# Rotary embedding: halves exchanged by on-chip transfers in place of permutation products

## The chip, the cores and the metric

The kernel runs on 1 core of one Trainium2 chip. The metric is the time of one execution on the device in microseconds (us). TensorE multiplies, VectorE and ScalarE work on tiles, GpSimd does small work on tiles and issues transfers, SyncE issues the weight loads.

## What is computed

Two blocks of a transformer in fp32 over 256 tokens of width 1024. The place of the change is the second block: in its second layer, queries and a key that the layers share are rotated by position (16 query heads of width 64, 4 key heads), and a sliding-window attention with sinks follows.

```python
def rotary(x, pos):
    half = HEAD_DIM // 2
    inv_freq = ROPE_THETA ** (-jnp.arange(half, dtype=jnp.float32) / half)
    ang = pos.astype(jnp.float32)[:, None] * inv_freq[None, :]
    cos = jnp.cos(ang)[None, :, None, :]
    sin = jnp.sin(ang)[None, :, None, :]
    x1, x2 = xf[..., :half], xf[..., half:]
    return jnp.concatenate([x1 * cos - x2 * sin, x2 * cos + x1 * sin], axis=-1).astype(x.dtype)
...
        else:
            j = layer - N_A_LAYERS
            q = rotary((hn @ swa_w_q[j]).reshape(B, S, SWA_Q_HEADS, HEAD_DIM), pos)
            o = sliding_window_sink_attention(q, k_shared, v_shared, swa_sinks[j])
            h = h + o.reshape(B, S, SWA_Q_HEADS * HEAD_DIM) @ swa_w_o[j]
        h = h + FFN_RES_SCALE * swiglu(rms_norm(h, ffn2_norm[layer]), ffn2_w_in[layer], ffn2_w_out[layer])
        if layer == N_A_LAYERS - 1:
            kv = (rms_norm(h, kv_norm) @ kv_w).reshape(B, S, 2, SWA_KV_HEADS, HEAD_DIM)
            k_shared = rotary(kv[:, :, 0], pos)
            v_shared = kv[:, :, 1]
```

## The kernel before

Every product is computed to fp32 accuracy out of two parts of each operand: ScalarE rounds a weight chunk of 128x2048 elements from `raw` to `w_hi` (`hi`, L749), VectorE takes the rest as `w_lo` (`lo`, L1384), and TensorE multiplies high by high, high by low and low by high. SyncE loads the chunks (1 MB each, L552) into a ring of three as `lo` gives a buffer free. Each engine has its own program, written out by hand in the order of the list `net`; semaphores tie them together. No scheduler moves anything: what stands first on an engine runs first.

Queries and keys lie transposed: features on the 128 partitions (two heads of 64), tokens along the row. A chunk is 256 features, so 128 x 512 elements. Rotation needs for each feature d of a head the feature d + 32 or d - 32, which lies on another partition. Before the change TensorE fetches it: `rope_` on TensorE (L2873) multiplies the chunk with the 128x128 table `turn_c`, a permutation with the sign in it, into a bank of the PSUM tile `Y`. VectorE's `rope_` then multiplies that bank with the sine table (L1993 for queries, L1997 for keys), and adds the cosine part (L1998); the cosine part of the queries is made by GpSimd (`times_cos`, L684), that of the keys by VectorE (L1996).

Five such products exist. One is for the keys: `rope_keys`, at the beginning of the swiglu that follows `kv_cols`, between its first and its second front product. Four are for the query chunks 0 to 3, in the stage `swa`. The stage handles 16 heads in 8 pairs, each with scores on TensorE (`pair_scores`, L2664), maxima on VectorE (L1857), exponentials on ScalarE (L1163), reciprocals on VectorE (L1866), scaling on GpSimd (L631), transposes on TensorE (`turns`, L2677), a copy out on VectorE (`probs_out`, L1874), and the context on TensorE (`pair_context`, L2685), which ScalarE (L1107) and VectorE (L1796) split into two parts for the output product (L2374). The products of the query chunks 2 and 3 (L2263) are interleaved with the first pairs. Chunk c is copied out of PSUM by ScalarE (`query`, L1176 for chunks 2 and 3), and pairs 2c and 2c + 1 need it rotated. The waits that matter here on TensorE are those of `turn`, `pair_scores` and `pair_context`:

```python
pe.wait_ge(rotated, at.rot + p // 2 + 1)          # pair_scores(p)
...
pe.wait_ge(probs_copied, at.head + 2 * p + 2)     # pair_context(p)
```

The keys, once rotated, are copied by GpSimd into `kdup` (L665), which `swa` uses some 190 us later.

Of the kernel before, what the change touches and what calls it, by code (L numbers as in the profile page):

```python
# [52 lines left out]
def constants():  # L53

    i = np.arange(P)
    t = {}
    t["ident"] = np.eye(P)

    t["after"] = (i[:, None] > i[None, :])
    t["upto"] = (i[:, None] <= i[None, :])  # L60
    span, pair = [], []
    for m in LEVELS:
        half = (i // m) % 2
        mid = (i // (2 * m)) * 2 * m + m - 1
        tau, tok = i[:, None], i[None, :]
        right = (half[None, :] == 1) & (tau > mid[None, :]) & (tau <= tok)
        left = (half[None, :] == 0) & (tau > tok) & (tau <= mid[None, :])
        span.append(right | left)
        same = (i[:, None] // (2 * m)) == (i[None, :] // (2 * m))
        pair.append(same & (half[:, None] == 0) & (half[None, :] == 1))  # L70
    t["span"] = np.concatenate(span, 1)
    t["pair"] = np.concatenate(pair, 1)
    tok = np.arange(S)
    pool = []
    for w in POOL_WINDOWS:
        for b in range(TB):
            tau = b * P + i[:, None]
            inside = (tau <= tok[None, :]) & (tau > tok[None, :] - w)
            count = np.minimum(tok + 1, w).astype(np.float32)[None, :]
            pool.append(inside / count - (tau == tok[None, :]))  # L80
    t["pool"] = np.concatenate(pool, 1)
    q = tok.reshape(TB, P)
    swa = []
    for b in range(TB):
        qq = q[b][:, None]
        kk = tok[None, :]
        seen = slice(0, (b + 1) * P)
        swa.append(np.where((qq - kk >= 0) & (qq - kk < 128), 0.0, NEG)[:, seen])
    t["swa"] = np.concatenate(swa, 1)
    t["strict"] = (i[:, None] < i[None, :])  # L90
    half = 32
    freq = np.float32(10000.0) ** (-np.arange(half, dtype=np.float32) / np.float32(half))
    ang = tok.astype(np.float32)[None, :] * freq[:, None].astype(np.float32)
    t["cos"] = np.tile(np.cos(ang), (4, 1))
    t["sin"] = np.tile(np.sin(ang), (4, 1))
    turn = np.zeros((P, P))
    for d in range(P):
        if d % 64 < half:
            turn[d + half, d] = -1.0
        else:  # L100
            turn[d - half, d] = 1.0
    t["turn"] = turn
    t["suffix"] = -1.0 * (i[:, None] >= i[None, :])
    t["minus"] = -np.ones((P, P))
    return {k: np.ascontiguousarray(v, dtype=np.float32) for k, v in t.items()}


def build(nc, a, out):
# [15 lines left out]
    with ctx:  # L124
# [167 lines left out]

        turned, rotated = sem("turned"), sem("rotated")
        by_cos = sem("by_cos")
        kdup_in, sinks_put = sem("kdup_in"), sem("sinks_put")

        unseen_ready = sem("unseen_ready")
# [208 lines left out]
        def key_banks(i):  # L506

            return Y[:, 2 * i:2 * i + 2, :]

        def first_halves(at):  # L510

            return 8 if at.added == att_added[1] else 0
# [105 lines left out]
        def _(pool):  # L618
# [15 lines left out]
            for s, at in before:  # L634
# [20 lines left out]
                elif s[0] == "kv_cols":  # L655
                    pool.wait_ge(x_ready, at.x)
                    for to, src in ((rope[:, 0, :], a["cos"]), (rope[:, 1, :], a["sin"]), (turn_c, a["turn"]),
                                    (mask, a["swa"]),
                                    (sinks[:, 0:16], a["swa_sinks_2"][0].partition_broadcast(P))):
                        pool.dma_start(to, src).then_inc(swa_in, 16)  # L660
                elif s[0] == "swa":
                    pool.wait_ge(rotated, at.rot)
                    for row in range(2):
# [64 lines left out]
        def _(act):  # L728
# [438 lines left out]
            def swa(to, at):  # L1167
                n = at.chunk

                def query(c):  # L1170

                    act.wait_ge(chunk_done, n + c + 1)
                    if c < 2:
                        nc.scalar.activation(to[c], key_banks(c)[:, :, 0:S], ACT.Copy).then_inc(half_copied, 1)
                    else:
                        nc.scalar.activation(to[c], tiles(part_bank(c), 2), ACT.Copy).then_inc(cols_copied, 1)  # L1176

                hi(n + 2)
                query(0)
# [189 lines left out]
        def _(dve):  # L1369
# [340 lines left out]
                for j in range(1 + 3 * REL_TURNS, N_REL - 1):  # L1710
                    two(j)

            def swiglu(at, roots):
                n = at.chunk

                def units(j, t=None):
# [60 lines left out]
                    lo(b + 2, t)  # L1777

                three(0)
                with nc.vector.Fori(0, GLU_TURNS) as t:  # L1780
                    for j in range(1, 3):
                        three(j, t)
# [201 lines left out]

            def rope_(t, c, done, bank=None):

                turned_to = Y[:, c if bank is None else bank, :]
                cos, sin = (rope[:, i:i + 1, :].broadcast_to([P, 2, S]) for i in range(2))
                dve.wait_ge(turned, done + c + 1)
                if c >= 1:  # L1990
                    dve.wait_ge(rotated, done + c)
                if t is qT:
                    again(V.tensor_tensor(tiles(rot[1], 2), tiles(turned_to, 2), sin, ALU.mult))  # L1993
                    dve.wait_ge(by_cos, c + 1)
                else:
                    V.tensor_tensor(tiles(rot[0], 2), halves(t, c), cos, ALU.mult)  # L1996
                    again(V.tensor_tensor(tiles(rot[1], 2), tiles(turned_to, 2), sin, ALU.mult))  # L1997
                V.tensor_tensor(halves(t, c), tiles(rot[0], 2), tiles(rot[1], 2), ALU.add).then_inc(rotated, 1)  # L1998

            def key_added(to, at):  # L2000

# [122 lines left out]
            V.memset(first_rows[0:P - 1, :], 0.0).then_inc(first_rows_cleared, 1)  # L2124
            for i, (s, at) in enumerate(before):
                if s == ("norm", "same"):
                    rope_keys(at)
                elif s == ("norm", "ahead"):
                    (last, last_at) = before[i - 1]
                    if lagging(i):  # L2130
# [23 lines left out]
                elif s[0] == "relu_ff":  # L2154
                    relu_ff(at, before[i - 1][1] if lagging(i - 1) else None)
                elif s[0] == "swiglu":
                    swiglu(at, before[i - 1][1] if lagging(i - 1) else None)
                elif s[0] == "swa":
                    swa(at)
                elif s[0] == "att":  # L2160
# [6 lines left out]
        def _(pe):  # L2167
# [370 lines left out]
            def swiglu(at, same, final, lag):  # L2538
# [20 lines left out]
                    pe.wait_ge(cols_copied, at.copied)  # L2559
                front_part(n, h, l, 0, Y[:, 0, :], split, range(3))  # L2560
                if same:
                    rope_keys(at)
                front_part(n + 1, h, l, 0, Y[:, 1, :], split, (0, 2))
                if not same:
                    turn_block(1, at.xn, C)
# [11 lines left out]
                    spread_roots(lag)  # L2577
                front_turn(at)
                pair_chunk(n + 3, hl, 1)
                if at.rot > 0:  # L2580
                    pe.wait_ge(rotated, at.rot)
                if lag is not None:
                    pe.wait_ge(spread_copied, roots_of(lag))
                down(0)
# [105 lines left out]
            def swa(at):  # L2690
# [9 lines left out]

                def turn(c):

                    if c < 2:
                        pe.wait_ge(cols_added, at.added + c + 1)
                    else:
                        pe.wait_ge(cols_copied, at.copied + c - 1)
                    rope_(qT, c, c % 2)

                def pair_scores(p):

# [16 lines left out]
                def part_rows(r, b):  # L2727

                    if r == 0:
                        if b == 0:  # L2730
                            pe.wait_ge(rotated, at.rot + 4)
                        else:
                            pe.wait_ge(ctx_lo, at.ctx + 5)
                    pe.wait_ge(ctx_lo, at.ctx + 2 * r + 2)
# [19 lines left out]
                query(3, 0)  # L2754
                turns(0, at)
                pair_scores(3)
                turn(2)
                turns(1, at)
                query(3, 1)
                pair_context(0)  # L2760
                pair_scores(4)
                turns(2, at)
                pair_context(1)
                turn(3)
                pair_context(2)
                pair_scores(5)
                turns(3, at)
# [48 lines left out]
            def att(kind, specs, at):  # L2816
# [50 lines left out]
                for b in range(TB):  # L2867
                    for r in (2, 3):
                        att_rows(r, [b])

            def rope_(t, c, bank):

                mm(Y[:, bank, :], turn_c, halves(t, c), start=True, stop=True).then_inc(turned, 1)  # L2873

            def rope_keys(at):
                pe.wait_ge(cols_added, at.added)
                pe.wait_ge(swa_in, 16 * 5)
                rope_(kT, 0, 2)

            def kv_cols_(at):  # L2880

# [193 lines left out]
```

## Time and profile before

| | |
|---|---|
| median of 3 runs | 1768.75 us (1768.62 to 1769.47) |
| span of the profiled execution | 1766.7 us |
| median above that span | 2.05 us |
| TensorE busy | 1751.5 us, 99% |
| VectorE busy | 1209.9 us, 68% |
| ScalarE busy | 860.2 us, 49% |
| GpSimd busy | 70.8 us, 4% |

The span runs from the first to the last instruction of one profiled execution; the page gives no time of its own for that execution outside the span, so it is set beside the median. Engines are PE (TensorE's matmuls), PEld (its weight loads), DVE (VectorE), ACT (ScalarE), POOL (GpSimd) and SP (SyncE); a q behind the name is the engine's queue, where waits and issues of DMAs are. Matmul ends are modelled and overlap the next, so starts tell more than durations.

### The profile page before, as it was taken

The numbers are of one execution on the slowest core, as the hardware profiler recorded it, in microseconds if no ns is written. First come the engines' busy times: TensorE is split into PE (matmuls) and PEld (weight loads), VectorE is DVE, ScalarE is ACT, GpSimd is POOL, SyncE is SP. The second block draws the span as 40 slices with busy tenths as digits, with TensorE's granted clock in tenths as the row PEclk, the third lists the DMA queues.
The fourth block names the chain that finished last, engine by engine and source line by source line (L and its number), as shares of the span: only waits on it lengthen the run. The fifth ranks groups of instructions, "written<-read, shape, count | busy, mean of one in ns | idle before, by whom it ended". The sixth has DMA issues, their size and how long they took to land. (4 is left out here: it accounts for less than half of the span.)

```text
span 1766.7 us, 24775 instructions
## 1 busy us (share of the span) xinstructions
PE 1751.5 (99%) x9851; PEld 1508.6 (85%) x9851; DVE 1209.9 (68%) x1280; ACT 860.2 (49%) x1063; POOL 70.8 (4%) x115
## 2 busy tenths in 40 slices
PE   9999999999999999999999999999999999999998
PEld 7988888888888888888888888888888888888887
DVE  7775575557566576667777766766686667876665
ACT  7545464446555464446333466533453334653343
POOL 1000000000120000000000000000010000310000
PEclk9999999999999999999999999999999999999999
DMA  9526355555656355555655543556556555245652
GB/s 311 192 95 215 120 191 191 190 192 185 197 168 208 130 178 190 190 190 180 214 171 191 195 162 123 177 190 203 179 188 205 188 190 190 96 161 197 197 183 95
DMA packets 215522, 318.40 MB, mean 180 GB/s; under 512 B 5650, under 2 KB 175778, under 8 KB 215443
## 3 DMA queue, kind: packets, MB, share of 16 engines
q1 hardware_dynamic: 210370, 300.70, 50.9%
q0 software_dynamic: 4928, 16.33, 2.9%
q8 instruction: 56, 0.92, 0.2%
q10 hardware_dynamic: 144, 0.26, 0.0%
q14 instruction: 24, 0.19, 0.0%
HBM read 315.70 MB, written 1.05 MB: 179 GB/s over the span
## 5 line engine op out<-in xcount | busy, mean ns | idle before, releaser
L1384 DVE TENSOR_TENSOR w_lo<-raw,w_hi 128x2048 fp32r<-128x2048 f32 x275 | 629.2, 2289 | 267.7 <-ACT w_hi L749 266.9
L749 ACT ACTIVATE w_hi<-raw 128x2048 fp32r<-128x2048 f32 x282 | 538.5, 1911 | 255.5 <-PE Y L2374 160.1
L2210 PE MATMUL C<-at_hl,w_hi 128*128 128x512 f32 x1424 | 339.0, 390 | 0.0
L2210 PEld LDWEIGHTS C<-at_hl,w_hi 128*128 128x128 f32 x1424 | 264.9, 188 | 53.4
L2374 PE MATMUL Y<-w_hi,hid_h 128*128 128x512 f32 x692 | 215.6, 393 | 0.9 <-DVE hid_l L1796 0.5
L2374 PE MATMUL Y<-w_lo,hid_h 128*128 128x512 f32 x692 | 213.8, 390 | 0.0
L2374 PE MATMUL Y<-w_hi,hid_l 128*128 128x512 f32 x692 | 213.4, 390 | 0.0
L2214 PEld LDWEIGHTS C<-at_hl,w_lo 128*128 128x128 f32 x1424 | 183.0, 191 | 7.2
L2214 PE MATMUL C<-at_hl,w_lo 128*128 128x256 f32 x1424 | 185.2, 283 | 0.0
L2374 PEld LDWEIGHTS Y<-w_lo,hid_h 128*128 128x128 f32 x692 | 129.9, 188 | 28.0
L2374 PEld LDWEIGHTS Y<-w_hi,hid_l 128*128 128x128 f32 x692 | 129.9, 188 | 27.8
L2374 PEld LDWEIGHTS Y<-w_hi,hid_h 128*128 128x128 f32 x692 | 124.1, 189 | 23.0 <-DVE hid_l L1796 0.9
L1060 ACT ACTIVATE arena<-arena 128x512 f32<-128x512 f32 x40 | 25.3, 632 | 200.4 <-DVE arena L1753 147.3
L2210 PE MATMUL C<-mem_hl,w_hi 128*128 128x512 f32 x320 | 76.2, 390 | 0.0
L2210 PEld LDWEIGHTS C<-mem_hl,w_hi 128*128 128x128 f32 x320 | 59.4, 188 | 11.9
L2276 PE MATMUL Y<-at_hl,w_hi 128*128 128x512 f32 x256 | 64.8, 395 | 0.0
L1753 DVE TENSOR_REDUCE arena<-C 128x512 f32<-128x1024 f32 x30 | 36.7, 1224 | 38.8 <-PE C L2214 38.8
L2374 PE MATMUL Y<-w_hi,at_hl 128*128 128x512 f32 x208 | 57.6, 391 | 0.0
L998 ACT ACTIVATE arena<-arena 128x512 f32<-128x512 f32 x28 | 17.7, 632 | 76.2 <-DVE arena L1663 75.8
L2276 PEld LDWEIGHTS Y<-at_hl,w_hi 128*128 128x128 f32 x256 | 46.1, 189 | 8.7 <-issue 0.3
L1666 DVE TENSOR_TENSOR hid_l<-arena,hid_h 128x512 fp32r<-128x512 f32 x28 | 19.4, 692 | 43.4 <-ACT hid_h L999 43.4
L1720 DVE TENSOR_REDUCE arena<-C 128x512 f32<-128x1024 f32 x40 | 48.7, 1217 | 0.0
(401 smaller groups left out, 2296.8 us busy)
## 6 DMA issues: line engine op xcount, KB each, us to landing
raw<-in_ffn_w_in SPq DMA_DIRECT2D x88, 1024.0 KB, 5.1
raw<-in_w_ff SPq DMA_DIRECT2D x64, 1024.0 KB, 5.4
raw<-in_ffn_w_out SPq DMA_DIRECT2D x44, 1024.0 KB, 5.0
raw<-in_w_mem_kv SPq DMA_DIRECT2D x16, 1024.0 KB, 5.6
raw<-in_w_qkv SPq DMA_DIRECT2D x12, 1024.0 KB, 5.3
raw<-in_sb_w_qkv SPq DMA_DIRECT2D x12, 1024.0 KB, 5.2
raw<-in_w_in_ab SPq DMA_DIRECT2D x8, 1024.0 KB, 10.5
raw<-in_w_mem_q SPq DMA_DIRECT2D x8, 1024.0 KB, 5.1
```

The source lines that it names most:

```text
L749: nc.scalar.activation(w_hi[:, n % RING, :], raw[:, n % RAW, :], ACT.Copy).then_inc(hi_split, 1)
L998: nc.scalar.activation(full[j % 3], relu[j % 3], ACT.Square)
L1060: nc.scalar.activation(relu[j % 2], total[0], ACT.Silu).then_inc(cols_copied, 1)
L1384: V.tensor_tensor(w_lo[:, n % RING, :], raw[:, n % RAW, :], w_hi[:, n % RING, :].bitcast(f32), ALU.subtract).then_inc(lo_split, 1)
L1666: V.tensor_tensor(hid_l[:, j % 3, :], full[j % 3], hid_h[:, j % 3, :].bitcast(f32), ALU.subtract).then_inc(hid_lo, 1)
L1720: V.reduce_sum(tiles(total[1], 2), halves_of(1), X).then_inc(up_summed, 1)
L1753: V.reduce_sum(tiles(total[0], 2), halves_of(0), X).then_inc(gate_summed, 1)
L2210: mm(tiles(C[:, 2 * pair + i, :], 2), wh[:, k, i * P:(i + 1) * P], hl[:, k, :, :], start=k == 0, stop=False)
L2214: last = mm(C[:, 2 * pair + i, S:2 * S], wl[:, k, i * P:(i + 1) * P], hl[:, k, 0, :], start=False, stop=k == KT - 1)
L2276: mm(tiles(banks[i], 2), wh[:, k, i * P:(i + 1) * P], hl[:, k, :, :], start=k == 0, stop=False)
L2374: last = mm(Y[:, 2 * b + half, :], still[:, part], moving[:, k, half * 512:(half + 1) * 512], start=first and k == 0 and j == 0, stop=end ...
```

## The change

The partner half is fetched in another way in three of the five cases. For the keys, GpSimd issues four DMAs, each of 32 partitions x 512 elements, which write the exchanged quarters of `kT` into `rot[1]`; VectorE multiplies these in place with the sine table. VectorE's rotation of the keys moves from behind `kv_cols` to behind the first `three(0)` of the swiglu. For the query chunks 2 and 3, ScalarE waits for its own copy of the chunk and then issues four such DMAs into a free part of `xn`. The query chunks 0 and 1 are still turned by a product. The sign moves from the permutation into the sine table. TensorE loses the products with the keys and with the chunks 2 and 3, and some waits on `rotated` that kept banks of `Y` from being overwritten.

```diff
-    t["sin"] = np.tile(np.sin(ang), (4, 1))
+    t["sin"] = np.tile(np.concatenate([-np.sin(ang), np.sin(ang)], 0), (2, 1))
...
+        def other_half(t, c, q):
+
+            first = 32 * (q + 1 - 2 * (q % 2))
+            return halves(t, c)[first:first + 32, :, :].rearrange("p a b -> p (a b)")
+
+        def swapped(c):
+
+            return xn[:, 0, (c - 2) * 512:(c - 1) * 512]
...
+                    pool.wait_ge(cols_added, at.added + 1)
+                    for q in range(4):
+                        pool.dma_start(rot[1][32 * q:32 * q + 32, :], other_half(kT, 0, q)).then_inc(keys_swapped, 16)
...
                         nc.scalar.activation(to[c], tiles(part_bank(c), 2), ACT.Copy).then_inc(cols_copied, 1)
+                        act.wait_ge(cols_copied, at.copied + c - 1)
+                        for q in range(4):
+                            act.dma_start(swapped(c)[32 * q:32 * q + 32, :], other_half(qT, c, q)).then_inc(queries_swapped[c - 2], 16)
...
                 three(0)
+                if keys:
+                    rope_keys(at)
...
-                turned_to = Y[:, c if bank is None else bank, :]
                 cos, sin = (rope[:, i:i + 1, :].broadcast_to([P, 2, S]) for i in range(2))
-                dve.wait_ge(turned, done + c + 1)
+                by_sin = swapped(c) if t is qT and c >= 2 else rot[1]
+                if t is kT:
+                    dve.wait_ge(keys_swapped, 64)
+                    V.tensor_tensor(tiles(rot[0], 2), halves(t, c), cos, ALU.mult)
+                    other = rot[1]
+                elif c >= 2:
+                    dve.wait_ge(queries_swapped[c - 2], 64)
+                    other = swapped(c)
+                else:
+                    dve.wait_ge(turned, c + 1)
+                    other = Y[:, bank, :]
                 if c >= 1:
                     dve.wait_ge(rotated, done + c)
+                again(V.tensor_tensor(tiles(by_sin, 2), tiles(other, 2), sin, ALU.mult))
                 if t is qT:
-                    again(V.tensor_tensor(tiles(rot[1], 2), tiles(turned_to, 2), sin, ALU.mult))
                     dve.wait_ge(by_cos, c + 1)
-                else:
-                    V.tensor_tensor(tiles(rot[0], 2), halves(t, c), cos, ALU.mult)
-                    again(V.tensor_tensor(tiles(rot[1], 2), tiles(turned_to, 2), sin, ALU.mult))
-                V.tensor_tensor(halves(t, c), tiles(rot[0], 2), tiles(rot[1], 2), ALU.add).then_inc(rotated, 1)
+                V.tensor_tensor(halves(t, c), tiles(rot[0], 2), tiles(by_sin, 2), ALU.add).then_inc(rotated, 1)
...
                 if same:
-                    rope_keys(at)
+                    pe.wait_ge(cols_added, at.added)
...
-                if at.rot > 0:
-                    pe.wait_ge(rotated, at.rot)
...
                         if b == 0:
-                            pe.wait_ge(rotated, at.rot + 4)
+                            pe.wait_ge(cols_copied, at.copied + 2)
...
                 pair_scores(3)
-                turn(2)
                 turns(1, at)
...
                 pair_context(1)
-                turn(3)
                 pair_context(2)
```

Line numbers of the kernel with the change are higher by some 10 to 25 behind its first new functions. On TensorE, in `swa`, the rows around the fourth chunk's product (L2873) before: L2685 are contexts, L2664 scores, L2677 transposes.

```order
L2685 MATMUL Y<-arena 64x256 x2
L2685 MATMUL Y<-arena 64x128 x2
L2873 MATMUL Y<-arena 128x512
L2685 MATMUL Y<-arena 64x256 x2
L2685 MATMUL Y<-arena 64x128 x2
```

With the change (L2708 are the contexts) only the contexts of pairs 1 and 2 stand there.

```order
L2708 MATMUL Y<-arena 64x256 x2
L2708 MATMUL Y<-arena 64x128 x2
L2708 MATMUL Y<-arena 64x256 x2
L2708 MATMUL Y<-arena 64x128 x2
L2687 MATMUL C<-arena 128x128 x2
```

The product is gone and nothing took its place; the same holds for the third chunk's product between `pair_scores(3)` and `turns(1)`. On ScalarE, in `swa`, this stands around the copy of the fourth query chunk (L1190 the copy, L1177 exponentials, L1121 a context's high part) with the change.

```order
L1177 ACTIVATE arena<-arena 128x257
L1190 ACTIVATE arena<-Y 128x512
L1193 DMA xn<-arena 32x512 x4
L1121 ACTIVATE hid_h<-Y 128x256
L1177 ACTIVATE arena<-arena 128x129
```

Before, L1107 (now L1121) followed L1176 (now L1190) directly; now four DMA issues and a wait for the copy stand between them. On VectorE, from the end of `kv_cols` into the swiglu, before (L2008 to L1998 are the keys' rotation, L1384 low parts):

```order
L2003 TENSOR_TENSOR arena<-Y,arena 128x512
L1384 TENSOR_TENSOR w_lo<-raw,w_hi 128x2048
L2008 TENSOR_SCALAR arena<-arena 128x16
L1996 TENSOR_TENSOR arena<-arena 128x512
L1997 TENSOR_TENSOR arena<-Y,arena 128x512
L1998 TENSOR_TENSOR arena<-arena 128x512
L1384 TENSOR_TENSOR w_lo<-raw,w_hi 128x2048 x2
L1738 TENSOR_TENSOR arena<-Y,arena 128x512
```

With the change, at the place where the rotation stands now (L1401 are the low parts, L1746 ends `units(1)`):

```order
L1746 TENSOR_TENSOR hid_l<-arena,hid_h 128x512
L1401 TENSOR_TENSOR w_lo<-raw,w_hi 128x2048
L2033 TENSOR_SCALAR arena<-arena 128x16
L2010 TENSOR_TENSOR arena<-arena 128x512
L2020 TENSOR_TENSOR arena<-arena 128x512
L2023 TENSOR_TENSOR arena<-arena 128x512
```

The four instructions moved behind the third low part of the swiglu's first group, just ahead of its loop.

## Rows read from the trace of the kernel before

**Rows 1.** The page's first part: busy time, share of the span, instructions.
```profile
span 1766.7 us, 24775 instructions
PE 1751.5 (99%) x9851; PEld 1508.6 (85%) x9851; DVE 1209.9 (68%) x1280; ACT 860.2 (49%) x1063; POOL 70.8 (4%) x115
```

**Rows 2.** Windows: length, busy of PE, PEld, DVE, ACT, POOL, clock, DMA share, GB/s.
```profile
1314.00:1330.00 16.00, 16.00 (x128) 15.39 (x128) 10.66 (x12) 8.75 (x10) 2.43 (x4) 1.00 0.68 209
1526.00:1543.00 17.00, 17.00 (x135) 12.93 (x135) 13.99 (x46) 11.44 (x33) 11.66 (x15) 1.00 0.21 76
...
1536.50:1541.50 5.00, 5.00 (x44) 2.94 (x42) 3.83 (x13) 3.45 (x12) 3.17 (x5) 1.00 0.00 0
```

**Rows 3.** Timeline of TensorE, keys' product: start, length, engine, line, operation.
```profile
1318.68 1.12 PE L2187 MATMUL Y<-w_hi,mem_hl 128*128 128x256 f32 x8
...
1319.65 1.02 PE L2873 MATMUL Y<-arena 128*128 128x512 f32 x2
...
1322.42 1.12 PE L2187 MATMUL Y<-w_lo,mem_hl 128*128 128x256 f32 x8
```

**Rows 4.** Timeline of TensorE and its weight loads behind the products of chunks 2, 3.
```profile
1532.17 0.78 PEld L2677 LDWEIGHTS C<-ident,arena 128*128 128x128 f32 x6 [0.47 <-POOL arena L631]
...
1532.37 0.82 PE L2677 MATMUL C<-ident,arena 128*128 128x128 f32 x6
...
1540.30 0.63 PEld L2685 LDWEIGHTS Y<-arena 128*64 128x64 f32 x8 [0.76 <-DVE arena L1874]
```

**Rows 5.** Timeline of VectorE, swa stage, around the third and fourth chunk.
```profile
1532.87 0.17 DVE L1866 RECIPROCAL arena<-arena 128x4 f32<-128x4 f32 x1
...
1537.34 0.42 DVE L1796 TENSOR_TENSOR hid_l<-Y,hid_h 128x256 fp32r<-128x256 f32 x1 [1.71 <-ACT hid_h L1107]
...
1539.09 1.01 DVE L1874 COPY arena<-C 128x384 f32<-128x384 f32 x2
1540.41 0.69 DVE L1993 TENSOR_TENSOR arena<-Y,arena 128x512 f32<-128x512 f32 x1 [0.30 <-PE Y L2873]
```

**Rows 6.** Timeline of VectorE: the keys' rotation, and its later place.
```profile
1320.53 0.16 DVE L2008 TENSOR_SCALAR arena<-arena 128x16 f32<-128x16 f32 x1
...
1322.03 0.69 DVE L1998 TENSOR_TENSOR arena<-arena 128x512 f32<-128x512 f32 x1
...
1348.33 2.29 DVE L1384 TENSOR_TENSOR w_lo<-raw,w_hi 128x2048 fp32r<-128x2048 f32 x1 [1.46 <-ACT w_hi L749]
1352.01 1.22 DVE L1753 TENSOR_REDUCE arena<-C 128x512 f32<-128x1024 f32 x1 [1.40 <-PE C L2214]
```

**Rows 7.** GpSimd's issues of the kdup copy, and their landing (line L665).
```profile
1323.02 2.43 POOL L665 DMA_DIRECT2D arena<-arena  x4 [15.37 <-DVE arena L1998]
...
DMA to landing us min/median/max: 3.7/3.7/4.2
```

**Rows 8.** Timeline of queues: an issue on ScalarE's, two on SyncE's.
```profile
1763.57 0.40 ACTq L802 DMA_DIRECT2D out<-xn  x1
...
1.17 0.84 SPq L563 DMA_DIRECT2D x<-in_x  x2
```

**Rows 9.** Timeline of ScalarE around the copies of chunks 2 and 3.
```profile
1526.13 0.57 ACT L1176 ACTIVATE arena<-Y 128x512 f32<-128x512 f32 x1
1527.79 0.41 ACT L1163 ACTIVATE arena<-arena 128x129 f32<-128x129 f32 x1 [1.09 <-DVE arena L1857]
...
1536.09 0.60 ACT L1176 ACTIVATE arena<-Y 128x512 f32<-128x512 f32 x1 [1.82 <-PE Y L2263]
1536.92 0.38 ACT L1107 ACTIVATE hid_h<-Y 128x256 fp32r<-128x256 f32 x1 [0.24 <-PE Y L2685]
```

**Rows 10.** DMA issues: count, KB each, median us from issue to landing.
```profile
raw<-in_ffn_w_in SPq DMA_DIRECT2D x88, 1024.0 KB, 5.1
...
arena<-in_pool POOLq DMA_DIRECT2D x2, 512.0 KB, 7.8
...
out<-xn ACTq DMA_DIRECT2D x1, 256.0 KB, 2.6
```

More of the change, by code:

```diff
@@ L98, in constants @@
         if d % 64 < half:
-            turn[d + half, d] = -1.0
+            turn[d + half, d] = 1.0
         else:
@@ L294, in build @@
         by_cos = sem("by_cos")
+        keys_swapped = sem("keys_swapped")
+        queries_swapped = [sem(f"queries_swapped{c}") for c in (2, 3)]
         kdup_in, sinks_put = sem("kdup_in"), sem("sinks_put")
@@ L1711, in relu_ff, with swiglu @@
                     two(j)
-            def swiglu(at, roots):
+            def swiglu(at, roots, keys):
                 n = at.chunk
@@ L2126, in _ @@
                 if s == ("norm", "same"):
-                    rope_keys(at)
+                    continue
                 elif s == ("norm", "ahead"):
@@ L2156, in _ @@
                 elif s[0] == "swiglu":
-                    swiglu(at, before[i - 1][1] if lagging(i - 1) else None)
+                    swiglu(at, before[i - 1][1] if lagging(i - 1) else None, net[i - 1] == ("norm", "same"))
                 elif s[0] == "swa":
@@ L2561, in swiglu @@
                 if same:
-                    rope_keys(at)
+                    pe.wait_ge(cols_added, at.added)
                 front_part(n + 1, h, l, 0, Y[:, 1, :], split, (0, 2))
@@ L2701, in turn @@
                 def turn(c):
[L2703 to L2707, printed above, removed]
+                    if c == 0:
+                        pe.wait_ge(swa_in, 16 * 5)
+                    pe.wait_ge(cols_added, at.added + c + 1)
+                    mm(Y[:, c, :], turn_c, halves(qT, c), start=True, stop=True).then_inc(turned, 1)
                 def pair_scores(p):
@@ L2869, in att @@
                         att_rows(r, [b])
[L2871 to L2878, printed above, removed]
             def kv_cols_(at):
```

## The prediction

> **What bounds the kernel now.** I read the page first. TensorE is busy 1751.5 of 1766.7 us [rows 1], so time can come only out of TensorE's own queue, or be lost by making it wait. The change touches two short stretches, so the next view is the busy time by window [rows 2]. In 1314 to 1330 us (the end of kv_cols and the start of the swiglu behind it, where the keys are rotated) TensorE is busy 16.00 of 16.00 us. In 1526 to 1543 us (the swa stage, third and fourth query chunk) it is busy 17.00 of 17.00, at a granted clock of 1.00, the upper level of 2.4 GHz. But a matmul's end is modelled, so "busy" does not prove that nothing was waited for. The idle notes of the weight loads tell the two stretches apart. In the first there is no such note around the product, and its price can be read from starts alone: eight products start at 1318.68 and end their slot 0.96 us later at 1319.64; the sixteen behind the turning product take 1.92 and end at 1322.42, where the next row starts, so they began in effect at 1320.50. One turning product takes 0.86 us [rows 3]. In the second stretch two weight loads show idle time. The load for the turns of pair 1, right behind the third chunk's product, starts at 1532.17 after 0.47 us idle that GpSimd's scaling ended, and its first transpose starts at 1532.37. The load for the context of pair 2, right behind the fourth chunk's product, starts at 1540.30 after 0.76 us idle that VectorE's copy L1874 ended, and this copy ran to 1539.09 + 1.01 = 1540.10 [rows 4, 5]. So the two removed query products stand in time that TensorE would have spent waiting anyway.
>
> **Keys: what is removed.** One product on TensorE, 0.86 us of a gapless stretch [rows 2, 3]: -0.86, if nothing behind it binds. On VectorE the four rotation instructions leave the place where they ran from 1320.53 to 1322.03 + 0.69 = 1322.72, 2.1 to 2.2 us, and stand after the swiglu's first three chunks. There VectorE has been idle 1.46 us when the low part L1384 starts at 1348.33, and is idle 1.40 again before the sum L1753 at 1352.01 [rows 6]. The rotation overfills the first gap by 2.2 - 1.46 = 0.7 us and the second one takes that in: cost nothing. Without this cover it would be 0.7 us. What is late next is one low part, by 0.7 us, and with it the load that waits for its buffer; neither is at the path's end. The swap is issued by GpSimd's queue as four DMAs. Their nearest row is the kdup copy, four DMAs from on-chip memory to on-chip memory, 2.43 us of issuing and 3.7 to 4.2 us to landing [rows 7]. They would land by about 1318.4 + 2.4 + 4.2 = 1325, 20 us before VectorE asks. Queued behind them on GpSimd are the next gain load and the kdup copies; the latter move from 1323.02 to about 1348, for a use at 1517. Bounds for the keys: -0.86 to -0.16; taken -0.86.
>
> **Queries: what is removed.** Two products. The third chunk's: the transposes behind it could not load weights before 1532.17, so at most 1532.37 - 1532.17 less a start, about 0.1, is won, not 0.86. The fourth chunk's: the context behind it waits for the copy that ends at 1540.10 and could not start before 1540.30, where it does start: nothing of its own [rows 4, 5]. So -0.1 of a nominal -1.72.
>
> **Queries: what is added.** ScalarE copies the chunk (L1176), waits for its own copy, and then issues four DMAs before it may go on. No row shows this exact thing. The nearest rows are one issue on ScalarE's own queue, 0.40 us, and two on SyncE's back to back, 0.84 us [rows 8]. Four times 0.40 to 0.42 is 1.6 to 1.7; the four pieces are smaller than those, so I take 1.6 us. Bounds: nothing, if ScalarE's queue passes them on at once, and 2.4 us, what four issues took on GpSimd's queue for the kdup copy [rows 7]; that is nearest in kind, an on-chip copy in four pieces, but on another engine.
> Third chunk: the copy ends at 1526.13 + 0.57 = 1526.70 and ScalarE is then idle 1.09 us until 1527.79. Four issues end at 1528.3, the exponentials are 0.5 us late, and the reciprocal that needs them runs at 1532.87, over 2 us later: hidden [rows 5, 9].
> Fourth chunk: the copy starts at 1536.09 (0.1 earlier with the above) and ends 0.60 later; the next thing on ScalarE is the context copy L1107 at 1536.92 [rows 9]. With four issues ahead of it, it starts at 1536.6 + 1.6 = 1538.2 or a little more, 1.3 to 1.4 us late. VectorE's in-order queue stands behind this copy: L1796 at 1537.34, the maxima of pair 4, then the copy L1874 at 1539.09, which releases TensorE's context of pair 2 [rows 5]. There is no idle time between these three, so the lateness passes whole: L1874 ends near 1541.45 and TensorE starts near 1541.65, not 1540.30. That is +1.35, with the -0.1 inside it. Behind it TensorE's rows, the maxima and the contexts follow each other in the same chain, and there is no slack that would give it back.
>
> **The landing.** The fourth swap's last DMA is issued at about 1537.9. The nearest rows: 2.6 us for a quarter megabyte on ScalarE's queue, 3.7 to 4.2 for the on-chip copy of GpSimd, and 5.1 for a megabyte on SyncE's [rows 7, 10]. In 1536.5 to 1541.5 us the DMA share is 0.00, so no other transfer stands before it [rows 2]. At 2.6 it lands at 1540.5, before VectorE, held up as above, reaches the rotation at about 1541.5: hidden. At 4.2 it lands at 1542.1 and costs 0.6; at 5.1, 1.5. If that cover were gone, the whole 2.6 us would stand on VectorE. The sine product now reads on-chip memory where it read PSUM; both forms take 0.69 us (L1998, two on-chip operands, against L1993 [rows 5, 6]): nothing.
>
> **Sum.** -0.86 + 1.35 = +0.5 us on the profiled execution: span 1766.7 to 1767.2. The median of the runs is 1768.75, 2.05 us above this span, and I keep that distance: 1769.25 us, forecast 1769.2. A difference under 0.2%, 3.5 us, cannot be told from none.
>
> By the Trainium skill, "DMA: Bandwidth & Descriptors", section "Anatomy of one DMA", a sequencer needs about 50 ns to dispatch a DMA. That sentence is about GpSimd's path; if it held for ScalarE, four issues would be an estimated 0.2 us and the sum would be about -0.9 us. The rows at 0.40 and 0.84 speak against it.
>
> **Rivals.**
> 1. The issues are nearly free on ScalarE. Then the context copy is not late (four issues in the 0.23 us between copy and context copy), the two query products still give only 0.1, and the keys give 0.86: -1.0, 1767.8 us. For it: the queue's row may show descriptor work beside the engine. Against it: two issues on one queue stand 0.42 apart. Chance 0.17.
> 2. The removed products count in full, 3 x 0.86 = 2.6 us: 1766.2. Only if the waits at 1532.17 and 1540.30 were shadows of the products and not of their releasers; but the idle notes name a releaser at both, and the copy ends only 0.20 us before the second start [rows 4, 5]. Chance 0.05.
> 3. The fourth swap lands late and VectorE stands at the rotation. From 3.6 us after the last issue each further us costs one, up to 5.1: +0.5 + 1.5 = +2.0, 1770.8 us. For it: the only on-chip copy took 3.7 to 4.2, and small pieces of 32 partitions are unmeasured. Chance 0.15.
> 4. The other side, slower by more than 0.2%: the same wait, once a landing takes over 3.6 + 3.0 = 6.6 us. At the 7.8 us of the loads of the pool tables [rows 10], the worst row near this size, it is +0.5 + 4.2 = +4.7, 1773.5 us. Against it: DMA share 0.00 in the window. Chance 0.05.
> 5. The keys' gain is eaten (VectorE's overfilled gap reaches TensorE, 0.7): +1.2, 1769.95. Chance 0.05.
> The forecast itself (a group of issues holds ScalarE 1.2 to 2.4 us, landings hidden) has 0.53; its own range is 1768.8 to 1770.0.
>
> **How the numbers follow.** Rival 2 lies below the range, rival 4 above; with edges of 1767.3 and 1771.1 about 0.12 is left out. Slower by over 0.2% is rival 4 and a piece of slow issues with a late landing: 0.06. Faster by over 0.2% needs more than all three products: 0.03. The rest, 0.91, is within.
>
> **What would show it.** The keys' product gone, and all that TensorE does behind it 0.86 us earlier. Between the fourth chunk's copy and the next ScalarE instruction some 1.6 us, and four queue rows of 0.35 to 0.42 there. TensorE's context of pair 2 with an idle note of over 1 us ended by L1874's successor. VectorE without a note of idle time before the rotations of chunks 3 and 4 that a DMA ended. The swa stage longer by 1.2 to 1.4 us, the stage of the keys shorter by 0.86. Wrong would be: ScalarE going on within 0.3 us of the copy, or the rotation of the fourth chunk waiting for its swap.

## The result

The change makes the kernel slower, by a little: 1771.33 us median of 21 runs (1769.70 to 1772.66) against 1769.01 us (1768.54 to 1769.73) of the kernel before, ratio 1.0012 with a 95% interval of 1.0006 to 1.0017 (the ratio is the recorded one; that of the two medians is 1.0013). That is within the 0.2% that I had named as the least one can tell, but with 21 runs of each the interval lies clear of 1, and the median is 0.2 us above my range. The times of the changed kernel also fall into two groups with nothing between them: six from 1769.70 to 1769.98 and fourteen from 1771.12 to 1771.55, and one at 1772.66. Those of before lie in one group. The profiled execution is one of the second group (1771.31 us, span 1769.5, 1.8 us around it).

The page of the kernel with the change, first part. TensorE's busy time fell by 1.3 us while the span grew by 2.8 [rows 1]:

```profile
span 1769.5 us, 24775 instructions
PE 1750.2 (99%) x9845; PEld 1508.5 (85%) x9845; DVE 1210.3 (68%) x1280; ACT 860.0 (49%) x1063; POOL 73.5 (4%) x119
```

**The keys.** The timeline of TensorE in the changed kernel, around the place of the removed product:

```profile
1316.95 1.12 PE L2212 MATMUL Y<-w_hi,mem_hl 128*128 128x256 f32 x8
1317.91 1.12 PE L2212 MATMUL Y<-w_lo,mem_hl 128*128 128x256 f32 x8
1318.87 3.04 PE L2212 MATMUL Y<-w_hi,mem_hl 128*128 128x256 f32 x24
1321.75 1.12 PE L2212 MATMUL Y<-w_lo,mem_hl 128*128 128x256 f32 x8
```

The eight products ahead of the place start at 1318.87 here (the first eight of the 24 in the third row) and at 1318.68 before, 0.19 later; the eight behind it at 1321.75 against 1322.42, 0.67 earlier [rows 3]. The difference is the 0.86 us of the sum. The timeline of VectorE where the keys' rotation stands now:

```profile
1346.12 0.17 DVE L2033 TENSOR_SCALAR arena<-arena 128x16 f32<-128x16 f32 x1
1346.20 0.69 DVE L2010 TENSOR_TENSOR arena<-arena 128x512 f32<-128x512 f32 x1
1346.80 0.69 DVE L2020 TENSOR_TENSOR arena<-arena 128x512 f32<-128x512 f32 x1
1347.52 0.69 DVE L2023 TENSOR_TENSOR arena<-arena 128x512 f32<-128x512 f32 x1
1348.13 2.29 DVE L1401 TENSOR_TENSOR w_lo<-raw,w_hi 128x2048 fp32r<-128x2048 f32 x1
1351.35 1.23 DVE L1770 TENSOR_REDUCE arena<-C 128x512 f32<-128x1024 f32 x1 [0.93 <-PE C L2239]
```

The gap ahead of the low part is gone, and the one ahead of the sum has shrunk from 1.40 to 0.93 us [rows 6]: VectorE absorbed the rotation.

**The queries.** The timeline of ScalarE and its queue around the copy of the fourth chunk (L1190), which answers to [rows 9]:

```profile
1535.29 0.60 ACT L1190 ACTIVATE arena<-Y 128x512 f32<-128x512 f32 x1 [1.15 <-PE Y L2288]
1535.91 2.44 ACTq L1193 DMA_DIRECT2D xn<-arena  x4
1538.40 0.38 ACT L1121 ACTIVATE hid_h<-Y 128x256 fp32r<-128x256 f32 x1 [2.52 <-issue]
```

The context copy follows the chunk's copy by 3.11 us instead of 0.83. The note "2.52 <-issue" names what held it: ScalarE's own queue. The view of line L1193 gives the price of one issue (514/610/613 are the least, median and greatest of eight, in ns) and the landing:

```profile
L1193 ACTq DMA_DIRECT2D xn<-arena x8: 514/610/613, 1526.1 to 1537.7; - x8
...
DMA to landing us min/median/max: 2.0/2.0/2.1
```

Then VectorE, in order, and TensorE's context of pair 2 behind it, which answer to [rows 4, 5]:

```profile
1538.82 0.43 DVE L1815 TENSOR_TENSOR hid_l<-Y,hid_h 128x256 fp32r<-128x256 f32 x1 [3.39 <-ACT hid_h L1121]
...
1540.51 1.01 DVE L1893 COPY arena<-C 128x384 f32<-128x384 f32 x2
1541.44 0.68 DVE L2020 TENSOR_TENSOR xn<-xn,arena 128x512 f32<-128x512 f32 x1
```

```profile
1541.58 1.19 PE L2708 MATMUL Y<-arena 128*64 128x256 f32 x8 [3.07 <-DVE arena L1893]
1542.70 1.66 PE L2687 MATMUL C<-arena 64*128 64x128 f32 x8
1544.28 1.40 PE L2700 MATMUL C<-ident,arena 128*128 128x128 f32 x6
1545.43 0.71 PE L2399 MATMUL Y<-w_hi,hid_h 128*128 128x512 f32 x2
```

Two things are to be seen. The context starts at 1541.58 after 3.07 us idle. And the three groups from there to the first output product take 1545.43 - 1541.58 = 3.85 us, where they took 2.29 before; the profile shows no wait of TensorE between them. The rows of before, from the context of pair 2 to the first output product:

```profile
1540.30 0.87 PE L2685 MATMUL Y<-arena 128*64 128x256 f32 x8
...
1542.59 0.71 PE L2374 MATMUL Y<-w_hi,hid_h 128*128 128x512 f32 x2
```

The windows of the changed kernel say why; the third number from the end is the granted clock:

```profile
1534.00:1541.50 7.50, 4.51 (x41) 3.17 (x39) 4.11 (x16) 2.59 (x11) 4.28 (x5) 1.00 0.20 53
1541.50:1545.70 4.20, 4.12 (x23) 2.94 (x24) 3.05 (x12) 3.16 (x8) 1.83 (x3) 0.59 0.00 0
1545.70:1552.00 6.30, 6.14 (x42) 4.09 (x41) 5.19 (x16) 3.26 (x15) 0.19 (x1) 1.00 0.00 0
```

Behind the idle stretch the clock was granted at 0.59 on the mean, and then at 1.00, 2.4 GHz, again. Shorter windows show the two levels apart:

```profile
1541.50:1541.80 0.30, 0.23 (x2) 0.20 (x4) 0.30 (x2) 0.30 (x3) 0.00 (x0) 1.00 0.00 0
1542.00:1545.40 3.40, 3.40 (x21) 2.30 (x16) 2.25 (x11) 2.36 (x4) 1.78 (x3) 0.50 0.00 0
1545.40:1545.70 0.30, 0.30 (x3) 0.30 (x3) 0.30 (x3) 0.30 (x3) 0.00 (x0) 1.00 0.00 0
```

In the idle stretch itself, and when TensorE goes on at 1541.58, the clock is still granted in full. It falls to 0.50, 1.2 GHz, about 0.4 us later, when TensorE is busy again, and is back in full at 1545.4.

### The profile page after: what moved, and what is told of

Same layout as the page of the kernel before. It is cut to its first block and busy times, and to the rows that moved or that the text cites. A ratio compares the mean times of both kernels' runs of the same rounds, so it can differ in the third digit from the quotient of the medians.

```text
span 1769.5 us, 24775 instructions
## 1 busy us (share of the span) xinstructions
PE 1750.2 (99%) x9845; PEld 1508.5 (85%) x9845; DVE 1210.3 (68%) x1280; ACT 860.0 (49%) x1063; POOL 73.5 (4%) x119
## 5 line engine op out<-in xcount | busy, mean ns | idle before, releaser
L1401 DVE TENSOR_TENSOR w_lo<-raw,w_hi 128x2048 fp32r<-128x2048 f32 x275 | 629.3, 2290 | 266.1 <-ACT w_hi L763 265.8
```

The source lines that it names most:

```text
L1401: V.tensor_tensor(w_lo[:, n % RING, :], raw[:, n % RAW, :], w_hi[:, n % RING, :].bitcast(f32), ALU.subtract).then_inc(lo_split, 1)
```

## The experiments

The theory after these rows: four issues hold ScalarE 2.5 us, this makes the context of pair 2 about 2 us late, and behind the idle time TensorE's clock falls, for 1.6 us more. Rivals: the landing, VectorE's on-chip operand, the moved rotation of the keys, the third chunk's issues. The runs come in two batches, beside 33 runs of the kernel before each (medians 1768.76 and 1768.75). All ratios have intervals of about 0.0009 on either side, 1.6 us, so only `idle_issues` is clear of 1 by its interval; the differences of the others are read from medians and their narrow groups of times, and from the rows, and small ones between runs of different batches are no more than a hint. `keys_only`, `idle_issues`, `sync_swap` and `filled` are the first batch, the other four the second.

**keys_only.** The queries' part is undone, the keys' part stays.

```diff
...
-                        act.wait_ge(cols_copied, at.copied + c - 1)
-                        for q in range(4):
-                            act.dma_start(swapped(c)[32 * q:32 * q + 32, :], other_half(qT, c, q)).then_inc(queries_swapped[c - 2], 16)
...
                 pair_scores(3)
+                turn(2)
                 turns(1, at)
...
                 pair_context(1)
+                turn(3)
                 pair_context(2)
...
```

> Only the keys are exchanged by transfers; the query chunks 2 and 3 are turned by products as before. Theory (ScalarE's issues in the swa stage cost all that was lost, the keys' part gives its product back): 0.86 us less than before, near 1768.1. Rival (the keys' part costs too, by VectorE's rotation standing in the swiglu): 1769.0 or more.

Measured: 1767.89 us (1767.74 to 1768.75, 11 runs), ratio 0.9995 (0.9986 to 1.0004); 0.87 below the before of its batch. That is the keys' term, 0.86, as near as medians can tell, and nothing of the loss is there.

**chunk2_swap.** Only the fourth chunk is turned by a product again; the third keeps ScalarE's four DMAs.

```diff
+                        if c == 3:
+                            return
                         act.wait_ge(cols_copied, at.copied + c - 1)
...
                 pair_context(1)
+                turn(3)
                 pair_context(2)
...
```

> The changed kernel with the fourth query chunk turned by a product as before; the third is still exchanged by ScalarE's four DMAs. Theory: the third chunk's issues are hidden behind ScalarE's wait for the maxima, all of the loss sits at the fourth chunk: keys 0.86 plus 0.1 gained, 1767.8, one group of times. Rival (each group of issues costs half): 1769.5.

Measured: 1767.63 us (1767.50 to 1768.08, 11 runs), ratio 0.9994 (0.9985 to 1.0003); 1.12 below before. It is not slower than `keys_only` but 0.26 us faster by the medians of two batches (0.08 by the profiled executions, 1767.72 and 1767.80), so the third chunk's issues are hidden, though they too take 2.53 us, and its exchange is worth a little at most. The timeline of ScalarE in this run shows what hides them: the exponentials start at 1528.78, late by the issues, yet the reciprocal that needs them starts only at 1532.28.

```profile
1525.54 0.57 ACT L1190 ACTIVATE arena<-Y 128x512 f32<-128x512 f32 x1
1526.15 2.53 ACTq L1195 DMA_DIRECT2D xn<-arena  x4
1528.78 0.41 ACT L1177 ACTIVATE arena<-arena 128x129 f32<-128x129 f32 x1 [2.66 <-DVE arena L1878]
```

The last row is a trap: its note names VectorE, but the queue's four issues fill the time from 1526.15 to 1528.68. The whole loss, 1771.33 less about 1767.6, is the fourth chunk's.

**idle_issues.** The suspected cost alone, added to the kernel before.

```diff
...
                         nc.scalar.activation(to[c], tiles(part_bank(c), 2), ACT.Copy).then_inc(cols_copied, 1)
+                        if c == 3:
+                            act.wait_ge(cols_copied, at.copied + c - 1)
+                            for q in range(4):
+                                act.dma_start(xn[32 * q:32 * q + 32, 0, 0:512],
+                                              kT[32 * (q + 1 - 2 * (q % 2)):32 * (q + 2 - 2 * (q % 2)), 0:2, :].rearrange("p a b -> p (a b)")).then_inc(idle_moved, 16)
...
+                if t is qT and c == 3:
+                    dve.wait_ge(idle_moved, 64)
```

> The kernel before, in which ScalarE also issues four DMAs of 32 x 512 elements behind its copy of the fourth query chunk; they copy parts of the keys to a place that nobody reads, and VectorE waits for them before the sum of that chunk. Theory (the issues themselves cost, about 0.61 us each): the context of pair 2 starts 2.1 to 2.3 us later than before, 1771.2; if TensorE's clock also falls behind the idle time, which is shorter here since the product is still there, up to 1772.9. Rival (the loss came from the landing or from VectorE's reading on-chip data): no more than 0.3 us above before.

Measured: 1772.45 us median, ratio 1.0015 (1.0006 to 1.0024), in two groups: five runs at 1770.69 to 1771.13 and six at 1772.45 to 1773.07. The lower group is 2.2 us above before, as the issues alone would have it. The upper one is 4.0 above; by the spans it is 3.7, as three of its six executions spent 0.3 to 0.8 us more outside their span. The profiled execution is of the upper group (1773.07 us). The row of ScalarE's queue in it, the timeline of TensorE from the fourth chunk's product (L2881) on, and a window:

```profile
1536.76 2.52 ACTq L1181 DMA_DIRECT2D xn<-arena  x4
```

```profile
1539.29 1.12 PE L2881 MATMUL Y<-arena 128*128 128x512 f32 x2
1542.51 1.40 PE L2693 MATMUL Y<-arena 128*64 128x256 f32 x8 [2.10 <-DVE arena L1880]
```

```profile
1543.00:1547.00 4.00, 4.00 (x25) 2.75 (x22) 2.64 (x13) 2.76 (x6) 1.70 (x3) 0.61 0.00 0
```

The context starts 2.21 us later than before (1542.51 against 1540.30 [rows 4]), and again the clock is 0.61 behind it. Nobody reads what these DMAs move, VectorE's sum has its operands where they always were, and VectorE's timeline has no wait for a DMA: the issues suffice for the whole loss.

**idle_two and idle_one.** The same with two DMAs of 64 partitions, and with one of 128.

```diff
-                            for q in range(4):
-                                act.dma_start(xn[32 * q:32 * q + 32, 0, 0:512],
+                            for q in range(2):
+                                act.dma_start(xn[64 * q:64 * q + 64, 0, 0:512],
...
```

> As the run with four unused transfers behind the fourth chunk's copy, but two of 64 x 512 elements. If an issue costs ScalarE 0.61 us whatever its size, the two take 1.2 us, the context copy is 1.0 us late, and the time is 1769.8 without a clock drop. Rival (the price goes by the bytes or rows): 2.4 us in all and 1770.8 to 1772.5 as with four.

> As before with one unused transfer of 128 x 512 elements. Price by the issue: 0.61 us, context copy 0.4 us late, 1769.2. Price by bytes or rows: 2.4 us, 1770.8 to 1772.5. If on-chip copies are as cheap to issue as the weight loads, 0.4 us and 1768.9.

Measured: 1769.53 us (1769.21 to 1770.35, 10 runs) and 1768.92 us (1768.71 to 1769.54, 10 runs), ratios 1.0004 (0.9995 to 1.0014) and 1.0002 (0.9992 to 1.0011), with nothing like the gap of `idle_issues` between their times. The queue's rows, of idle_two and then of idle_one:

```profile
1536.83 1.18 ACTq L1181 DMA_DIRECT2D xn<-arena  x2
```

```profile
1536.76 0.53 ACTq L1180 DMA_DIRECT2D xn<-arena  x1
```

All three kernels move the same 256 KB. One issue holds the queue 0.53 us, two 1.18, four 2.52 (`idle_issues`): the price on this queue goes by the number of DMAs and hardly by their size. The times are 0.3 us lower than expected by the issue. The context copy was late as expected (0.37 us in `idle_one`, 1.02 in `idle_two`), but TensorE's context only by 0.16 and 0.81, counted from the context of pair 1, since before the change the fourth product held it back by 0.14 (see the part on the prediction). So the time of `idle_one` is what I had expected of an issue as cheap as a weight load's, but its row, 0.53 us, is not. In `idle_two` TensorE's context of pair 2 starts 0.93 us later than before (0.12 of it stood already in the rows ahead), after 0.75 us idle, and the rows behind it run at the full clock (granted 1.00 in 1541.2 to 1545.0):

```profile
1541.23 0.87 PE L2693 MATMUL Y<-arena 128*64 128x256 f32 x8 [0.75 <-DVE arena L1880]
1542.04 0.93 PE L2672 MATMUL C<-arena 64*128 64x128 f32 x8
```

**filled.** The changed kernel with ten products of zeros (`FILL = 10`) in the stall.

```diff
                 pair_context(1)
+                pe.wait_ge(cols_copied, at.copied + 2)
+                for _ in range(FILL):
+                    mm(Y[:, 1, :], zeros[:, 0:P], zeros[:], start=True, stop=True)
                 pair_context(2)
```

> The changed kernel with ten products of zeros (128x512) on TensorE in the stall before the context of pair 2; their result is overwritten. Theory (1.6 to 1.8 us of the loss is the clock that falls to half behind 3.3 us of idleness): the context of pair 2 still starts late, but runs at the full clock, 1769.7 in nearly all executions and not 1771.4. Rival (the rows behind the stall are slow for another reason): 1771.3, and the granted clock has nothing to do with it.

Measured: 1769.69 us (1769.52 to 1770.13, 11 runs), ratio 1.0004 (0.9995 to 1.0013), one group. It is the lower group of the changed kernel; the upper one is gone. Its timeline of TensorE, where nine of the ten products have a record:

```profile
1539.01 2.11 PE L2788 MATMUL Y<-zeros 128*128 128x512 bf16 x9 [0.16 <-issue]
1541.92 0.87 PE L2709 MATMUL Y<-arena 128*64 128x256 f32 x8 [0.80 <-DVE arena L1894]
1542.72 0.93 PE L2688 MATMUL C<-arena 64*128 64x128 f32 x8
1543.58 0.87 PE L2701 MATMUL C<-ident,arena 128*128 128x128 f32 x6
1544.20 0.71 PE L2400 MATMUL Y<-w_hi,hid_h 128*128 128x512 f32 x2
```

The context starts just as late (3.94 us behind the context of pair 1 in both), but the stretch to the first output product takes 2.28 us instead of 3.85. TensorE did nothing useful in the stall and the kernel is 1.6 us faster for it by the medians (1.4 if each is set against the before of its own batch): that is the clock's share. The 0.80 us of idle time that were left did not bring the clock down.

**sync_swap.** The eight DMAs of the queries are issued by SyncE, each group behind the load ahead of it.

```diff
                         load(row(s[2], 0, r), (n + 4 + r) % RAW, n + 4 + r)
+                        if r >= 2:
+                            sp.wait_ge(cols_copied, at.copied + r - 1)
+                            for q in range(4):
+                                sp.dma_start(swapped(r)[32 * q:32 * q + 32, :], other_half(qT, r, q)).then_inc(queries_swapped[r - 2], 16)
...
-                        act.wait_ge(cols_copied, at.copied + c - 1)
-                        for q in range(4):
-                            act.dma_start(swapped(c)[32 * q:32 * q + 32, :], other_half(qT, c, q)).then_inc(queries_swapped[c - 2], 16)
```

> The changed kernel with the queries' eight DMAs issued by SyncE in place of ScalarE, between its weight loads. Theory: ScalarE goes on at once, the context of pair 2 waits as long as it did before the change (about 0.1 us less), no clock drop; keys 0.86 plus 0.1 us gained: 1768.0. Rival (the landing or the added on-chip operand costs): 1769.5 or more, with VectorE idle before the rotation of the fourth chunk.

Measured: 1767.52 us (1767.38 to 1767.78, 11 runs), ratio 0.9992 (0.9983 to 1.0001), one group. It is 1.24 us below before and the fastest of all; every one of its runs is below every one of the 33 runs of before, though the interval of the ratio still takes in 1. The timelines of SyncE, VectorE and TensorE in it:

```profile
1535.72 2.41 SPq L596 DMA_DIRECT2D xn<-arena  x4
```

```profile
1538.11 1.01 DVE L1894 COPY arena<-C 128x384 f32<-128x384 f32 x2
1539.58 0.70 DVE L2021 TENSOR_TENSOR xn<-xn,arena 128x512 f32<-128x512 f32 x1 [0.46 <-DMA xn<-arena]
```

```profile
1539.18 0.87 PE L2709 MATMUL Y<-arena 128*64 128x256 f32 x8 [0.85 <-DVE arena L1894]
...
1545.53 0.87 PE L2709 MATMUL Y<-arena 128*64 128x256 f32 x8 [0.22 <-DVE arena L1894]
```

The issues are as long on SyncE, but nothing waits behind them there. VectorE does wait for the landing, 0.46 us, and little of it reaches TensorE: the context of pair 3 (1545.53) now waits 0.22 us for VectorE, where before the change its row has no wait.

**late_issue.** ScalarE still issues, but for the fourth chunk behind the context copy.

```diff
...
                 query(3)
                 contexts(0, at, "swa")
+                swap(3)
                 exps("swa", 4, at)
```

> The changed kernel with ScalarE's four issues for the fourth chunk behind the context copy of pair 0, not ahead of it. Theory: the context copy is on time, so the context of pair 2 starts as early as before and the clock stays; but the exponentials of pair 4 are about 1 us late and the swap lands near the same time less the shift, so that VectorE waits about 1.2 us for it before the rotation, and the context of pair 3 is late by this: 1768.8 to 1769.2, one group of times. Rival (the order does not matter, the sum of ScalarE's work does): 1769.8 and 1771.4 as with the change.

Measured: 1767.87 us (1767.69 to 1769.35, 11 runs), ratio 0.9996 (0.9987 to 1.0005). The rival is out, and so is my number, which was 1 us too high. The timelines of ScalarE and VectorE:

```profile
1535.99 0.38 ACT L1121 ACTIVATE hid_h<-Y 128x256 fp32r<-128x256 f32 x1 [0.24 <-PE Y L2714]
1535.99 2.44 ACTq L1198 DMA_DIRECT2D xn<-arena  x4
```

```profile
1539.90 0.69 DVE L2026 TENSOR_TENSOR xn<-xn,arena 128x512 f32<-128x512 f32 x1 [0.72 <-DMA xn<-arena]
```

The queue began with the issues at 1535.99, while the context copy ran, so the wait on VectorE was 0.72 us and not 1.2; and most of those 0.72 us were absorbed behind it: TensorE waits 0.23 us for VectorE ahead of the context of pair 3. The eleven times are not one narrow group: nine lie at 1767.69 to 1768.17, and the highest, 1769.35, has a granted clock of 0.998 where the others have 0.999 or 1.000. Moving the issues behind one instruction took all but 0.35 us of their cost away, by the median of `sync_swap`.

## Why the prediction was wrong

**The keys' term** (-0.86) was right: 0.86 in the trace, 0.87 in `keys_only`. Rival 5 is out.

**The queries' removed products.** I took -0.1 of a nominal 1.72. In the trace of the change the transposes of pair 1 start 1532.37 - 1531.50 = 0.87 us earlier than before, where the keys had brought 0.67: 0.20 gained; `chunk2_swap` less `keys_only` is 0.26 by the medians, 0.08 by the profiled executions. Their weight load in the changed kernel still waits for GpSimd, now for 1.08 us instead of 0.47 [rows 4]:

```profile
1531.50 0.64 PEld L2700 LDWEIGHTS C<-ident,arena 128*128 128x128 f32 x6 [1.08 <-POOL arena L642]
```

The fourth product I took at nothing of its own. It held the context of pair 2 back by 0.14 us: before the change this context starts 1.21 us behind the start of VectorE's copy (1540.30 - 1539.09 [rows 4, 5]), in `sync_swap` 1.07 behind it (1539.18 - 1538.11), and in `idle_one`, where the copy is late and the product still there, also 1.07. So the term was right in kind and by about 0.2 too small; `sync_swap`, in which nearly nothing of the loss is left, gives 1.24 us for all three products, not 2.6. Rival 2 is out.

**The added issues: the first step that failed.** I followed the right path, from ScalarE's context copy through VectorE's queue to TensorE's context of pair 2, and mis-sized its first term: "I take 1.6 us". Four issues took 2.44 to 2.53. I had the value as a bound, 2.43 us of the kdup copy on GpSimd's queue [rows 7], and set it aside for two rows of another kind, a store of 0.40 and two loads of 0.84 [rows 8]. The sign that I had named, queue rows of 0.35 to 0.42, did not come: they are 0.51 to 0.61. The kdup row was the only one of an on-chip copy in four pieces, and it was within 0.1 us. With it my own formula gives a context late by 2.1 to 2.2 us and 1770.05 us in all; the lower group of the runs lies at 1769.7 to 1770.0. Rival 1, free issues, is out.

The same goes for the estimate from the Trainium skill, "DMA: Bandwidth & Descriptors", section "Anatomy of one DMA", where a dispatch is put at about 50 ns for GpSimd's path. The rows here do not bear it out as the price of an issue: they are ten times that, 0.51 to 0.61 us on ScalarE's queue and 0.50 on GpSimd's.

**The second step that failed, a term that is missing.** The working put TensorE's clock at nothing, without a reason: it never asked what the clock does when TensorE has stood still. It read the granted clock of 1.00 in 1526 to 1543 us [rows 2] and took it along into a kernel in which TensorE is idle 3.07 us there. The clock's fall costs 3.85 - 2.29 = 1.6 us in the profiled execution, much the same as the distance of the two groups (1.5 between their medians) and as what `filled` takes away. It makes the median 1771.33 and not about 1769.8. It took both steps to leave the range: the issues alone give the lower group, which is within it, and the forecast of 1769.25 with 1.6 for the clock would have been 1770.85, within it too.

**The landing.** 2.0 to 2.1 us against the 2.6 taken; hidden in the changed kernel, as forecast, but only since the issues had made VectorE late. Rivals 3 and 4 are out. "There is no slack that would give it back" was wrong in a small way: most of VectorE's 0.46 and 0.72 us of lateness vanished in `sync_swap` and `late_issue`.

**VectorE's operand.** The prediction took the sine product as 0.69 us in either place, "nothing". That holds for the fourth chunk (0.68). For the third it does not:

```profile
1532.95 0.66 DVE L1993 TENSOR_TENSOR arena<-Y,arena 128x512 f32<-128x512 f32 x1
...
1532.30 0.94 DVE L2020 TENSOR_TENSOR xn<-xn,arena 128x512 f32<-128x512 f32 x1
```

The first row is of before, the second of the changed kernel: 0.28 us more, and the sum behind it took 1.13 instead of 0.96. The copy behind them, which TensorE's context of pair 1 needs, still ended 2.3 us ahead of that context (1535.34 and 1537.64), so the price was hidden. What makes these two slower here and not at the fourth chunk, no run shows.

**The sum as it should have been**: -0.86 (keys), -0.2 (third chunk), +2.1 (issues on the path, with the 0.14 of the fourth product inside it), +1.6 in the executions where the clock falls: +2.6, and +1.0 in the others. Measured against the 1769.01 of before: +2.4 and +0.8. The 2.05 us that I kept between span and median was about 0.25 us too much: in the profiled executions since the distance is 1.8 to 1.9, but for 2.6 in `idle_issues`.

Of the changed kernel and of `idle_issues` one execution each has a trace, and both are of the upper group. That the two groups are the clock's rests on their distance, on `filled`, and on what was noted of every execution, its span and its mean granted clock. In the changed kernel the six of the lower group have spans of 1767.9 to 1768.2 at 0.999; the fourteen of the upper one have 1769.3 to 1769.7, ten of them at 0.998 and four at 0.999; the one at 1772.66 has 1770.9 at 0.997. In `idle_issues` five of the six upper ones are at 0.998 and none of the lower. The profiled execution ran 3.4 us at half clock; that takes 0.001 off the mean over the span, which is this difference.

What stays open is why the clock fell in 15 of 21 executions of the changed kernel, if the one at 1772.66 is counted with the fourteen, and in 6 of 11 of `idle_issues`, whose idle time is shorter, and not in the others. Nor does it need this stall: two of the 66 runs of the kernel before the change in these batches (1769.92 and 1769.98 us, spans 1768.1 and 1768.2, clock 0.998) have the same mark, and where the clock fell in them no trace shows.

## What to carry to other kernels

Here the transfer that replaced a product was paid for at its issue. Count the DMAs, take the price of one from the row nearest in kind, and look at what is queued behind them on the issuing engine; give them to a queue on which nothing waits, or put them behind the instruction that others wait for. And where a change can leave TensorE idle for 2 us or more in the middle of dense work (2.10 and 3.07 us here, in some executions and not in others; 0.75 in `idle_two`, 0.80 in `filled` and 1.16 in the profiled execution of before, at 1503 us, were each followed by a granted clock of 1.00, and nothing between was measured), price the rows behind the stall at the lower clock too: the stall's own length is then only a part of the cost.

The gain at stake was small: the best of the variants is 1.24 us faster than the kernel before, 0.07%.

## What the runs showed of the hardware

- An issue of an on-chip DMA of 32 partitions x 512 elements held ScalarE's queue 0.61 us and SyncE's 0.59 (medians of eight), GpSimd's 0.50 (median of four), while a 1 MB weight load took 0.37 on SyncE's in the kernel before. One of 128 partitions took 0.53 us, two of 64 took 0.54 and 0.61. Four pieces held ScalarE 2.44 to 2.53 us in all, one copy of the same 256 KB 0.53: over four times as long.
- These copies landed 2.0 to 2.3 us after issue on ScalarE's and SyncE's queues; the same shape on GpSimd's took 1.8 to 2.0, where the kdup copy had needed 3.7 to 4.2 [rows 7].
- The same program fell into two groups of times 1.5 us apart. By the evidence above it is TensorE's clock, which did or did not fall behind one idle stretch. In the profiled execution TensorE was idle 3.07 us at a granted clock of 1.00, went on at 1541.58 at 1.00, and ran at 0.50 from about 1542.0 to 1545.4.
